# The first and last tile's fourth convolution chunk on ScalarE and Pool, and a moved output projection

### What is the reference?

```python
def mixer_c(a, g, w_dw, b_dw, ln_g, ln_b):
    h = a * jax.nn.sigmoid(g)                                      # GLU
    h = causal_depthwise_conv(h, w_dw) + b_dw                      # width 31, 512 channels
    h = layernorm(h, ln_g, ln_b)
    return jax.nn.silu(h)

def mixer_d(bg, cg, xin, w_dw):
    return bg * causal_depthwise_conv(cg * xin, w_dw)              # width 3

# layer 0: mixers A and B; layer 1: mixers C and D; x is (4, 8192, 1024)
for layer in range(2):
    hn = rmsnorm(h, norm_mix_g[layer])
    ...
        z = hn @ odd_w_in[o]                                       # (B, S, 2560)
        ...
        h = h + jnp.concatenate([yc, yd], axis=-1) @ odd_w_out[o]
    h = h + swiglu(rmsnorm(h, norm_ffn_g[layer]), ffn_w_gate[layer], ffn_w_up[layer], ffn_w_down[layer])
return rmsnorm(h, final_norm_g)
```

### What does the change do?

In the first and last tile the convolution's fourth chunk is taken from VectorE: for each of its 31 taps ScalarE writes the product of the shifted input and the tap's weight into one of four buffers, and Pool adds it to the accumulator, two products and two adds for each step of the up projection. VectorE's 93 other taps go in the order of `TAPS3`. At the end, the last tile's output projection stands behind the first part of the second down half of tile 6 (it stood behind all of that half), the two other parts follow it, the layer-norm sums stand inside the first half, the last tile's normalized rows are transposed by DMA instead of TensorE, and its up projection is no longer split into 384 and 128 columns.

```diff
+PTAPS = 2
+TAPS4 = [(c + n, j) for c in (0, 2) for j in range(CK) for n in range(2)]
+TAPS3 = sorted([(c, j) for c in range(3) for j in range(CK)], key=lambda a: (a[1] + (8 if a[0] == 2 else 0), a[0]))
 # weight_order
-            out += out1
+            out += out1 + down(1, 1)[1:]
-            out += down(1, 0) + down(1, 1)
+            out += down(1, 0) + down(1, 1)[0:1 if i + 1 < nt else 3]
 # by_dma
-    return (t >= 4 and gi < 2) or (t >= 3 and gi == 2) or (2 <= t < nt - 1 and gi == 3)
+    return (t >= 4 and gi < 2) or (t >= 3 and gi == 2) or (t >= 2 and gi == 3)
 # TensorE, last tile (i == nt - 1)
                 for b in out_odd(i):
-                    if b > 1:
-                        tr(i, 3, b - 2)
-                tr(i, 3, 2)
+                    pass
+                for part in rest:
+                    pass
-            for fc in ffn_up(1, i, split=None if i + 1 < nt else ((0, 384), (384, T))):
+            for fc in ffn_up(1, i):
 # TensorE, tile before the last
                 for part in ffn_down(1, i, 0):
-                    pass
-                for part in ffn_down(1, i, 1):
-                    if part == 0:
+                    if part == 1:
                         ln_sums(i + 1)
+                rest = ffn_down(1, i, 1)
+                next(rest)
 # ScalarE
+        def conv_products(t, n):
+            for _ in range(n):
+                if n_prod[0] == CK:
+                    return
+                j = n_prod[0]
+                n_prod[0] += 1
...
+                if j > 3:
+                    w.wait_ge(S.ptap, (t, 3, j - 4))
+                e.activation(out=Fp[4 + j % 4][:, 0:T], in_=hc[:, 3, 2 + j:2 + j + T], func=AF.Copy,
+                             scale=cw[:, 3 * CK + j:3 * CK + j + 1]).then_inc(*S.prod.up((t, j)))
                 for fc in ffn_up(0, i + 1, range(6) if i else range(1, 6)):
-                    pass
+                    if i == 0:
+                        conv_products(i, PTAPS)
             for fc in ffn_up(1, i):
+                if i + 2 == nt:
+                    conv_products(i + 1, PTAPS)
 # VectorE
+                c, j = (TAPS3 if t in (0, nt - 1) else TAPS4)[conv["next"]]
-                c, j = 2 * (k // (2 * CK)) + k % 2, k % (2 * CK) // 2
                 down_resid(1, i, 0)
                 ln_rest(i + 1)
-                down_resid(1, i, 1)
 # Pool
+        def conv_sums(t, n):
+            for _ in range(n):
...
+                w.wait_ge(S.prod, (t, j))
...
+                    w.wait_ge(S.ptap, (t, 3, j - 1))
+                    e.tensor_tensor(out=rows, in0=Fp[4 + j % 4][:, 0:T], in1=rows,
+                                    op=ALU.add).then_inc(*S.ptap.up((t, 3, j)))
                 for fc in ffn_up(range(6) if i else range(1, 6)):
-                    pass
+                    if i == 0:
+                        conv_sums(i, PTAPS)
             for fc in ffn_up():
+                if i + 2 == nt:
+                    conv_sums(i + 1, PTAPS)
 # SP, last tile
                 use(2)
                 done(2)
+                dma_tr(i, 3)
```

More of the change, by code:

```diff
@@ L327, in build @@
     S.tap = signal("conv_tap")
+    S.prod = signal("conv_product")
+    S.ptap = signal("conv_tap_pool")
     S.lsq = signal("ln_squared")
@@ L404, in fresh_rows, with tapped @@
         return S.resid, (("o0", t, b, 1), ("dn", 0, t, 1, b), ("o1", t, b, 1), ("dn", 1, t, 1, b))[gi - 1]
+    def tapped(t, c):
+        return S.ptap if c == 3 and t in (0, nt - 1) else S.tap, (t, c, CK - 1)
     lent_pos = {s: [p for p in range(len(units)) if slots[p] == s] for s in LENT}
@@ L565, in up_step, with ffn_up @@
                     proj((name, lead, t, fc, sg), pos, view, oc, src, sg)
-        def ffn_up(lead, t, js=range(6), split=None):
+        def ffn_up(lead, t, js=range(6)):
             src, segs = (src_of(t), esegs(t)) if lead == 0 else (hB, [(0, T)])
@@ L574, in ffn_up @@
                     up_ = gp
[L575 to L585, removed]
+                for b in (blocks_of(t) if lead == 0 else range(NB)) if j == js[0] else ():
+                    w.wait_ge(*normed(t, 3 if lead else 1, b))
                 for oc in range(4 if j < 5 else 2):
                     fc = j * 4 + oc
-                    if split is not None and fc < 2:
-                        continue
                     up_step(lead, t, fc, oc, (gp, gv), (up_, uv), src, segs)
@@ L597, in made @@
         def made(lead, t, k):
-            sg = ([(384, T)] if t == nt - 1 and k < 2 else [(0, T)]) if lead else esegs(t)
+            sg = [(0, T)] if lead else esegs(t)
             return S.act, (lead, t, k, sg[-1])
@@ L791, in act_program @@
         w = Waits(e)
-        hnt_taken, fp_taken, v_count, z_count = {}, {}, [0], [0]
+        hnt_taken, fp_taken, v_count, z_count, n_prod = {}, {}, [0], [0], [0]
         def square(t, gi, b):
@@ L889, in silu, with ffn_up @@
             fp_taken[st] = S.act, (lead, t, fc, segs[-1])
[L891 to L896, removed]
+        def ffn_up(lead, t, js=range(6)):
             for fc in range(js[0] * 4, min(FC, js[-1] * 4 + 4)):
-                if split and fc < 2:
-                    continue
                 silu(lead, t, fc, [(0, T)] if lead else esegs(t))
@@ L905, in in_odd @@
             for c in range(4 if t else 0):
-                w.wait_ge(S.tap, (t - 1, c, CK - 1))
+                w.wait_ge(*tapped(t - 1, c))
                 e.activation(out=hc[:, c, 0:32], in_=hc[:, c, T:W], func=AF.Copy).then_inc(*S.carry.up((t, c)))
@@ L939, in in_odd @@
                 tr_copy(t - 1, 3, c + 2)
+        def conv_products(t, n):
[4 more added lines that the diff above has]
+                n_prod[0] += 1
+                if j == 0:
+                    w.wait_ge(S.c2, "all")
+                    w.wait_ge(S.glu, (t, 3, segs_of(t)[-1]))
+                    w.wait_ge(S.gated, (max(t, 1), NB - 1))
+                    if t > 0:
+                        w.wait_ge(S.carry, (t, 3))
+                if j > 3:
+                    w.wait_ge(S.ptap, (t, 3, j - 4))
+                e.activation(out=Fp[4 + j % 4][:, 0:T], in_=hc[:, 3, 2 + j:2 + j + T], func=AF.Copy,
+                             scale=cw[:, 3 * CK + j:3 * CK + j + 1]).then_inc(*S.prod.up((t, j)))
         def ln_squares(t):
             for c in range(4):
-                w.wait_ge(S.tap, (t, c, CK - 1))
+                w.wait_ge(*tapped(t, c))
                 w.wait_ge(S.dgate, (t, c))
@@ L1005, in act_program @@
                 for fc in ffn_up(0, i + 1, range(6) if i else range(1, 6)):
-                    pass
+                    if i == 0:
+                        conv_products(i, PTAPS)
+                if i == 0:
+                    conv_products(i, CK)
                 ln_squares(i)
@@ L1014, in act_program @@
                 in_odd(i + 1, not by_dma(nt, i, 3))
-                split = ()
             else:
[L1017 to L1023, removed]
+                squares(i, 3)
+            n_prod[0] = 0
+            for fc in ffn_up(1, i):
+                if i + 2 == nt:
+                    conv_products(i + 1, PTAPS)
                 if i + 1 == nt and fc == 3:
@@ L1040, in act_program @@
             elif i + 1 < nt:
+                conv_products(i + 1, CK)
                 ln_squares(i + 1)
@@ L1153, in pump @@
                     return
-                t, k = conv["t"], conv["next"]
+                t = conv["t"]
+                c, j = (TAPS3 if t in (0, nt - 1) else TAPS4)[conv["next"]]
                 conv["next"] += 1
-                c, j = 2 * (k // (2 * CK)) + k % 2, k % (2 * CK) // 2
                 src, col = hc[:, c, 2 + j:2 + j + T], cw[:, c * CK + j:c * CK + j + 1]
@@ L1187, in in_odd @@
                     empties(group, S.glu, (t, c, sg))
+                three = t in (0, nt - 1)
                 if c == 1:
-                    conv.update(t=t, next=0, ready=2 * CK)
+                    conv.update(t=t, next=0, ready=16 if three else 2 * CK)
                 if c == 3:
-                    conv["ready"] = 4 * CK
+                    conv["ready"] = (3 if three else 4) * CK
                 pump(rate[0])
@@ L1334, in dve_program @@
                 scale(i, 3, 3)
-                split = (0, 384), (384, T)
-            for fc in ffn_up(1, i, split=split):
+                down_resid(1, i - 1, 1)
+            for fc in ffn_up(1, i):
                 pump(3 if i + 2 < nt else 4)
@@ L1436, in in_odd @@
                 done(n)
+        ptap = [0]
+        def conv_sums(t, n):
+            for _ in range(n):
+                if ptap[0] == CK:
+                    return
+                j = ptap[0]
+                ptap[0] += 1
+                rows = acc[:, 3, :]
+                w.wait_ge(S.prod, (t, j))
+                if j == 0:
+                    w.wait_ge(S.c2, "all")
+                    for p in lent_pos[6][-1:] if t == 0 else ():
+                        if p in known_released:
+                            w.wait_ge(signals[known_released[p][0]], known_released[p][1])
```

(34 more changed lines are left out.)

### What did one profiled run look like?

How to read it: one execution, slowest core, us unless ns; L and a number is a source line. 1 busy time by engine, 2 the same in 40 slices (tenths; PEclk the granted TensorE clock), 3 DMA queues, 4 the chain that set the end, 5 groups by cost and what they waited for, 6 DMA issues and landing times.

```text
span 2650.3 us, 38040 instructions; the slowest of 8 cores (2640.5 to 2650.3 us)
## 1 busy us (share of the span) xinstructions
PE 2572.5 (97%) x13030; PEld 1230.6 (46%) x13030; DVE 1586.1 (60%) x2378; ACT 685.6 (26%) x1183; POOL 338.5 (13%) x548
## 2 busy tenths in 40 slices
PE   6899998999999999999999999999999999999998
PEld 3484644444444444444444444444444444444443
DVE  5523886754568554784638837487366855479632
ACT  4422214222132221322223212222123222131221
POOL 3101003101011011100101111201111001010100
PEclk9999999999999999999999999999999999999999
DMA  9698996997479764853647545465546646463352
GB/s 220 143 209 178 219 238 169 189 226 217 157 204 216 217 213 156 249 172 135 238 152 218 185 163 195 154 237 166 189 180 197 206 153 214 158 195 138 137 183 103
DMA packets 151724, 496.17 MB, mean 187 GB/s; under 512 B 85200, under 2 KB 85584, under 8 KB 108400
## 3 DMA queue, kind: packets, MB, share of 16 engines
q1 hardware_dynamic: 136848, 406.90, 45.2%
q0 software_dynamic: 14688, 86.83, 17.9%
HBM read 482.98 MB, written 63.96 MB: 206 GB/s over the span
## 4 chain that ended last, share of the span: by engine, by line
PE 90%; DMA 6%; DVE 2%; issue 1%; ACT 1%; POOL 0%; SPq 0%; DVEq 0%; ACTq 0%; POOLq 0%
PE ps L452 54%; PE ps L615 20%; PE ps L460 12%; DMA kept<-sb_wr 4%; DMA sb_wr<-w_units 2%; PE ps L641 1%; PE ps L444 1%; DMA sb_h<-x 1%; DVE sb_h L1122 0%; DVE sb_hnt L1059 0%; DVE sb_h L1119 0%; PE ps L504 0%; PE ps L488 0%; ACT sb_hnt L802 0%; POOL sb_rsd L1401 0%
## 5 line engine op out<-in xcount | busy, mean ns | idle before, releaser
L452 PE MATMUL ps<-sb_hA,sb_wr 128*128 128x512 bf16 (+1 forms) x4160 | 834.5, 362 | 0.8 <-DVE sb_h L1122 0.8
L452 PE MATMUL ps<-sb_hB,sb_wr 128*128 128x512 bf16 (+1 forms) x3200 | 691.9, 378 | 11.7 <-DMA sb_wr<-w_units 7.9
L1172 DVE SCALAR_TENSOR_TENSOR sb_acc<-sb_hc,sb_cw,sb_acc 128x512 f32<-128x512 bf16 x960 | 670.5, 751 | 0.0
L452 PEld LDWEIGHTS ps<-sb_hA,sb_wr 128*128 128x128 bf16 x4160 | 406.4, 98 | 420.1 <-issue 3.2
L615 PE MATMUL ps<-sb_wr,sb_actT 128*128 128x512 bf16 x2612 | 573.3, 380 | 4.2 <-DVE sb_h L1122 3.4
L452 PEld LDWEIGHTS ps<-sb_hB,sb_wr 128*128 128x128 bf16 x3200 | 311.4, 98 | 384.4 <-issue 18.3
L1135 DVE TENSOR_TENSOR sb_actT<-ps,sb_Fall 128x512 bf16<-128x512 f32 (+2 forms) x376 | 246.4, 656 | 343.9 <-PE ps L452 327.6
L886 ACT ACTIVATE sb_Fall<-ps 128x512 f32<-128x512 f32 (+2 forms) x376 | 214.1, 571 | 888.8 <-PE ps L452 668.6
L1122 DVE TENSOR_TENSOR sb_h<-ps,sb_h 128x512 f32<-128x512 f32 x256 | 164.0, 685 | 425.7 <-PE ps L615 344.4
L615 PEld LDWEIGHTS ps<-sb_wr,sb_actT 128*128 128x128 bf16 x2612 | 254.5, 98 | 312.2 <-issue 11.8
L802 ACT ACTIVATE sb_hnt<-sb_h 128x1024 bf16<-128x1024 f32 x161 | 168.8, 1050 | 345.2 <-DVE sb_h L1122 339.8
(11 more groups left out here) (118 smaller groups left out, 1125.6 us busy)
## 6 DMA issues: line engine op xcount, KB each, us to landing
sb_wr<-kept SPq DMA_DIRECT2D x240, 1024.0 KB, 6.5
sb_wr<-w_units POOLq DMA_DIRECT2D x53, 1024.0 KB, 15.5
sb_wr<-kept SPq DMA_DIRECT2D x52, 896.0 KB, 4.7
kept<-sb_wr SPq DMA_DIRECT2D x36, 1024.0 KB, 14.6
sb_g<-grow SPq DMA_DIRECT2D x38, 512.0 KB, 9.6
sb_h<-x SPq DMA_DIRECT2D x33, 512.0 KB, 11.2
out<-sb_h POOLq DMA_DIRECT2D x28, 512.0 KB, 3.6
sb_wr<-w_units POOLq DMA_DIRECT2D x10, 896.0 KB, 12.8
```

What stands on the lines that cost most here:

```text
L452: i = e.matmul(p[:, 0:n], view[:, k, oc * 128:(oc + 1) * 128], src[:, k, seg[0]:seg[1]], start=k == 0, stop=k == KC - 1)
L1172: e.scalar_tensor_tensor(out=acc[:, c, :], in0=src, scalar=col, in1=acc[:, c, :], op0=ALU.mult, op1=ALU.add).then_inc(*S.tap.up((t, c, j)))
```

### How long did it take before?

| what | us |
|---|---|
| time, lowest of three runs | 2656.76 |
| time, median of three runs | 3097.11 |
| time, highest of three runs | 3138.09 |
| the profiled execution's own time | 2651.84 |
| span of the profile (slowest core) | 2650.3 |
| spans of the eight cores | 2640.5 to 2650.3 |
| TensorE busy | 2572.5 (97%) |
| VectorE busy | 1586.1 (60%) |
| ScalarE busy | 685.6 (26%) |
| Pool busy | 338.5 (13%) |

### What happened to the run time?

The kernel now needs 1.5% more time.

The changed kernel took 2695.93 us in the median (2693.87 to 3175.23, four runs); the runs of before beside it had a median of 2876.94 us and a lowest of 2654.97 us. The ratio of after to before is 1.0152, with a 95% interval of 1.0128 to 1.0177: about 40 us slower. The profiled execution took 2693.87 us, its slowest core 2692.3 us, 42.0 us more than before.

The account below looks back on a forecast made before the run. The prediction took TensorE to bound the kernel, 97% of the span at full clock. Its terms, 24 + 19 - 4, about 39 us over the profiled 2651.8, gave 2690 us, range 2655 to 2722.

Parts of the forecast that it names:

- A Pool add costs VectorE about 1.1 us: Under the up projections beside the split convolution: each Pool add takes 1.1 us of VectorE's tap time, against 0.66 per tap.
- step of one product and four taps beside two adds, 5.4 us: Up projections beside the split convolution: a step with two adds takes VectorE about 5.4 us, beyond TensorE's 3.46.
- Tile 0's steps end 24 us late: Tile 1's up projections, over tile 0's taps: thirteen steps of 5.4 us end some 24 us late, TensorE's lead already used.
- In tile 0 the statistics wait for Pool: Tile 0's statistics: Pool stands in a weight load until a store ends, so an earlier convolution gains nothing there.
- The last tile's steps cost 19 us: Tile 6's up projections, over the last tile's taps: about sixteen slow steps, less TensorE's remaining lead, cost about 19 us.
- the lead of four steps: Last tile's stretch: TensorE can run at most four steps ahead, by its eight banks; lead still unused reduces the loss.
- The end saves 3 to 4 us: Kernel's end: the moved output projection waits again, but transposes and waits after it go; some 3 us saved, 4 in the sum.

### Why was the prediction right in its main cause and wrong at the end of the kernel?

The main cause of the slowdown, 1.0152 of the time before, is that Pool's adds hold up VectorE's taps, so that VectorE becomes the limit of two up projections that TensorE had set the pace of. With these adds cut to one column, all else as in the change, the kernel took 1.0012 of the time before; with ScalarE's products cut to one column instead, the taps stayed held and the loss stayed (2697.49 us in one execution). The prediction said 2690 us and this mechanism; 2695.93 us was measured. The step of it that failed is the end of the kernel: it booked a saving of 3 to 4 us for the output projection that was moved ahead, and the end lost 5.3 us (mean of the eight cores), mostly because the wait before that projection grew from 3.4 to 9.4 us.

*A Pool add costs VectorE about 1.1 us, more than the 0.66 us tap that it replaces.* The mechanism was right and the size somewhat too large. Four taps beside two adds take 4.45 us on average (3.74 and 5.15), for 2.73 us without: 0.86 us for each add. The prediction read its price from one place in the old trace, where three taps took 3.16 us beside an add and 2.06 us without. Its step of one product and four taps beside two adds, 5.4 us, became 4.97 us where two adds fall into a step, and 6.7 us in the first two, where Pool had several products ready; over tile 0's 13 slow steps the mean is 5.3. The Trainium skill says it in "SBUF — State Buffer", section "Who interferes with whom": a VectorE instruction with two inputs in SBUF contends with a Pool instruction that reads SBUF. The traces agree: the taps, with two such inputs, stretch, while the product that reads PSUM stays at 0.68 us beside the adds.

*Tile 0's steps end 24 us late.* TensorE's down projection started 22.4 us late in the slowest cores, 23.6 in the mean of the eight. What the prediction left out is that part of it comes back: 5.0 us of the 23.6 by the last tile. With tile 0's chunk alone put back on VectorE the kernel took 1.0089 of the time before, 17 us less than with the whole change; the mean span of the cores fell by 19.5 us. So 24 us was the right size for the stretch, and some 19 us of it reach the end. It isn't a fixed share: in the runs with the same convolution 2.8 to 5.3 us came back, means of cores that differ by some 8 us among themselves, and where the adds touched only their own buffers and tile 0 lost 14.5 us, nothing did.

*In tile 0 the statistics wait for Pool, which stands in a weight load, and an earlier convolution doesn't move that.* The last add of tile 0's chunk ended some 25 us before Pool began those statistics, so the convolution doesn't set that wait. But TensorE's own lateness does move it: Pool's weight load waits for a store, and the wait that is left for TensorE fell from 7.9 to 3.8 us in the mean of the cores (from 7.6 to 6.5 in the two slowest). That the store runs on while TensorE is held up fits this and wasn't tested by itself. In the runs in which tile 0 lost nothing the wait was 6.7 and 7.2 us. This is most of what comes back.

*The last tile's steps cost 19 us.* 19.0 us in the mean of the cores, 18.9 in the profile. The size is partly luck. The prediction counted sixteen steps of 5.4 us, by its numbers some 31 us over TensorE's pace, and took off the lead of four steps that the banks allow TensorE, some 12 us. In the profile VectorE's first and fifteenth product are 72.2 us apart, 23.9 more than 14 steps of 3.45 us; by its last product 4.8 us of that are made up, as its taps run out; and the down projection still waits 5.7 us for these last products, so little is left of the lead. Both terms were too large by about the same amount.

*The end saves 3 to 4 us.* This is the term with the wrong sign: the end lost 5.3 us in the mean of the cores, 7.7 in the profile. (The prediction said some 3 us and took off 4 in its sum.) It saw that the output projection, moved ahead, would wait for a normalization chain that VectorE only starts after adding the first down half, and it still booked a saving. On every core that wait is 9.4 us, for 3.4 before. In the profile 1.0 us more is waited before the second down half. Some 2 us go to the down projection: its first 15 us, behind the wait for VectorE's late products, ran at a granted clock of 0.88, for 1.00 before. The transposes by DMA stood in their queue behind two weight loads that wait for this same projection, and TensorE waited 3.8 us for them (over the cores 1.4 to 3.8 us are waited there, on four of them for the transposes). These 3.8 us take the place of about 4 us of transposes and waits of before, so little is gained there. Two runs tell the parts apart, in the means of the cores: with the move alone undone the end took 192.6 us, and with the move but adds of one column 193.8 us, for 191.0 before and 196.2 with the change: the late convolution costs the end some 2 us, the move 3 to 4. With the statistics alone put ahead of the residual adds the wait of 9.4 us was gone and the end took 188.7 us: then the move does save 2 us.

So the sum is 23.6 - 5.0 + 19.0 + 5.3 = 42.9 us in the mean of the cores (22.4 - 7.0 + 18.9 + 7.7 = 42.0 in the profile), where the prediction had 24 + 19 - 4 = 39. The total came out nearly right because two errors partly cancelled: some 5 us too much at tile 0 and some 9 us too little at the end, 9 and 12 in the profile.

### What carries over to other kernels?

Work moved to Pool isn't free for VectorE when both read SBUF, as the taps and the adds do here: look in the trace for one place where the two already overlap, price the add by what VectorE's rows gain there, and move the work only if that price is below what VectorE is spared, or if it falls where VectorE has no such instruction. A projection that is moved ahead gains only if the chain that feeds it is moved ahead on its own engine too. A delay may be partly given back at a later wait for something that runs on meanwhile, but not reliably; and a stretch in which the cores of one execution differ is read from all of them, not from the slowest.

### What did the hardware show that was not expected?

Both engines lose in the overlap: the Pool add itself went from 1.26 us at the least to a median of 1.53 us while VectorE's taps stretched, so it isn't that one engine always goes first.

A wait of TensorE can cost it twice, but it doesn't always. Windows of TensorE in the changed kernel (window, its length, busy time and instructions, granted clock, DMA share, GB/s): the output projection behind its wait of 9.4 us, and the down projection behind it.

```profile
2532.20:2549.00 16.80, 16.80 (x65) 0.83 0.00 0
2548.00:2561.00 13.00, 13.00 (x61) 1.00 0.80 196
```

After the wait the granted clock of the stretch is 0.83, a mix of the two levels of 1.2 and 2.4 GHz, and 1.00 after it. With the statistics put ahead, and no wait before it, the same projection took 13.97 us at 1.00: 2.8 us less. But this is not a cost that the change brought. In the kernel before the wait was 3.4 us, and the first 48 of these 64 matmuls took 13.43 us; with the move alone undone they took 10.52 us behind the same wait:

```profile
2539.95 10.52 PE L471 MATMUL ps<-sb_wr,sb_mixO 128*128 128x512 bf16 x48 [3.42 <-DVE sb_h L1158]
```

Over the eight cores of the kernel before, each with that wait of 3.4 us, the whole projection, with two transposes inside, took 14.4 to 17.3 us at granted clocks of 1.00 to 0.83. What decides between them these runs don't show.
